# Tokens ahead of the dot products, and query weights in three pairs, in a one-core mixer and expert layer

## The chip, the cores and the metric

The kernel runs on one core of a Trainium2 chip. The metric is the time of one execution on the device in microseconds, the lower the better; three executions before the change gave the median that is shown below. One further execution was taken by the hardware profiler, and all rows below come from it.

## The reference, cut to what matters

One layer works on 256 tokens of width 2048. A mixer (two recurrent branches, merged and projected by `w_out`) gives the residual stream `h`. It is followed by a layer of experts, for which the change reorders work:

```python
f_lat = modulate(rmsnorm(h_lat, g_norm2[layer]), mod_l[3], mod_l[4])
h_lat = h_lat + mod_l[5] * peer_ffn(f_lat, ...)
...
q = (xb @ w_query).reshape(TOKEN_BLOCK, PEER_HEADS, 2, PEER_HALF)   # per block of 128 tokens
s = jnp.einsum('thsc,snc->thsn', q, sk)
sv, si = lax.top_k(s, PEER_TOPK)                                    # 16 of 128 keys, twice
cand = sv[:, :, 0, :, None] + sv[:, :, 1, None, :]                  # 256 sums, 16 of them kept
e_idx = ...                                                         # 16 experts per token and head
act = jax.nn.gelu(jnp.einsum('td,thkd->thk', xb, expert_u[e_idx]))
return jnp.einsum('thk,thkd->td', softmax(top_s) * act, expert_v[e_idx])
```

There are 2 tiles of 128 tokens, 8 heads and 16 experts per head. The kernel therefore has 2 x 8 x 16 = 256 rows: in one row, each of the 128 tokens of a tile has one expert. All is float32.

## The kernel before, in words

The program is written out by hand for each engine, in order, with semaphores between the engines. The function `peer` holds the end of the mixer and the experts.

**Output products and tokens.** `out_block(e)` on TensorE multiplies the mixer's result with a block of 512 columns of `w_out`; one product of 128x128x512 shows as two records in the trace. Blocks 0 and 1 do both token tiles, blocks 2 and 3 (`NP` is 4) the first tile, blocks 4 and 5 the second tile. `mixed_rows(e)` on VectorE adds each to `h`; `scaled` multiplies it by the norm's scale, `tokens(i)` sums the squares that ScalarE made and writes the normalised tile into `f[:, i]` in four pieces (L2028). TensorE transposes it (`transposes(i)`) for the query products. `gate2_vector` sums up one of the modulation vectors, which is stored to device memory by `store_gate2` and used at the end.

**Queries.** `first_query(i)` makes head 0 of tile i alone; `query_half(c, j)` makes half of head c for both tiles, and `query_scores(c)` the scores. ScalarE copies the results (`query_copy`, `score_copy`) at fixed rows of its own order. `select(i)` on VectorE picks the 16 experts of head i and releases their indices (L2095; L2119 for the two halves of head 0).

**Rows.** For row m, GpSimd gathers 128 rows of 8 KB of `expert_u` (u m) and of `expert_v` (v m), 1 MB each (L1779). VectorE makes the dot product of u m with the tokens (`dots`, L2192), ScalarE the gelu, VectorE the weight (L2162), ScalarE a diagonal matrix of it, and TensorE adds diagonal times v m (L2410, four products, eight records). There are five buffers for v (`NV`) and six for u; the first five u rows lie in the v buffers. So v m waits until TensorE has done row m - 5, or for m under 5 until dot m is done; from u 11 on, u m waits for dot m - 6. GpSimd goes through its gathers in one order, in which v is some ten rows behind u at first (`behind`): u0 to u7, v0 to v3, u8 to u14, v4, u15, v5, u16, v6, and so on.

**Query weights.** SP loads them in order into a ring of five 1 MB slots, each load (L262) as soon as its slot is free. A head's weights are two loads with 1 KB rows; `PAIRED` names heads whose weights come together with the next head's, as four loads with 2 KB rows, all of which the first of the two heads needs. The constants `FIRST_HALF_AT`, `FIRST_SCORES_AT` and `FIRST_COPY_AT` say at which rows of head 0 the products, scores and copies of head 2 stand, `SECOND_QUERY_AT` and its like where the second tile's first query stands.

The lines that set the order on VectorE, and where a pair's loads are planned, are:

```python
            dots(range(0, 4))
            mixed_rows(NP + 1)
            scaled_second()
            tokens(1)
...
            if c in PAIRED:
                done = query_done[c + 1]
                q_at += 2 * [[plan(w_q[:, u * QK:(u + 1) * QK, c * COLS:(c + 2) * COLS], next_slot(),
```

In the ring, the first two loads of head 2 take the slots of head 0's weights, which `first_query(1)` frees last.

Of the kernel before, what the change touches and what calls it, by code (L numbers as in the profile page):

```python
# [42 lines left out]
NKEYS, HEADS, TOPK = 128, 8, 16  # L43
NV, NDIAG = 5, 6
EARLY_HEADS = 2
PAIRED = (3, 5)
QK = 4
OUT_COLS = 512
NBOTH = 2
GROUP, LAG = 2, 4  # L50
FIRST_LAG, LAG_STEP = 10, 12
HALF_AT, SCORES_AT, COPY_AT = (2, 6), 9, 12
FIRST_HALF_AT, FIRST_SCORES_AT, FIRST_COPY_AT = (4, 6), 8, 11
PICK_AT, PICK_PIECES = 6, 3
EARLY_GROUP = 2
ROW_AT, ROW_COPY_AT = (0, 8), (6, 14)
SECOND_QUERY_AT, SECOND_SCORES_AT = 2, 4
SECOND_QUERY_COPY_AT, SECOND_SCORES_COPY_AT = 6, 9
TWO_PI_1 = 6.28125
TWO_PI_2 = float(np.float32(round((2 * np.pi - TWO_PI_1) * 2 ** 21) / 2 ** 21))  # L60
TWO_PI_3 = float(2 * np.pi - TWO_PI_1 - TWO_PI_2)
# [1551 lines left out]
def peer(nc, t, block, sem, w_ring, ident, mT, nT, scol, notfirst, units, load_unit, unit, unit_done, places, late_sems,  # L1613
# [21 lines left out]
    with ExitStack() as st:  # L1635
# [91 lines left out]
        @block.sync  # L1727
        def _(sp):
            sp.wait_ge(fin_used, mixer_done)
            sp.wait_ge(mods_out, 96)  # L1730
            for u in range(out_at[0][0] + RING, len(units)):
                slot = units[u][1]
                if slot < RING:
                    load_unit(sp, u)
                    if u == out_at[0][0] + RING:
                        for i in range(2):
                            sp.dma_start(h[:, i], t["x"][0, i * P:(i + 1) * P, :]).then_inc(x_in2, 16)
                else:
                    if slot == RING + len(held) - 1:
                        sp.wait_ge(hr_done, 1)  # L1740
                    sp.dma_start(held[slot - RING], units[u][0]).then_inc(held_in[slot - RING][0], 16)
            sp.wait_ge(q_full, NCH + 1)
            sp.dma_start(gf[0:1], t["g_final"].rearrange("(a n) -> a n", a=1)).then_inc(last_rows_in, 16)
            sp.wait_ge(mods_out, 128)
            sp.dma_start(gate2[0:1], mods_dram[0:1, 5 * D:6 * D]).then_inc(last_rows_in, 16)
            sp.wait_ge(fin_done, 1)
            sp.dma_start(t["out"][0, 0:P, :], h[:, 0]).then_inc(out_sem, 16)
            for c in (0, 2, 1, 3):
                cols = slice(c * 512, (c + 1) * 512)
                if c < 2:  # L1750
                    sp.wait_ge(fin_rstd, c + 3)
                else:
                    sp.wait_ge(fin_done, c)
                sp.dma_start(t["out"][0, P:2 * P, cols], h[:, 1, cols]).then_inc(out_sem, 16)
            sp.wait_ge(out_sem, 16 * 5)

        @block.gpsimd
        def _(pool):

            pool.wait_ge(fin_used, mixer_done)  # L1760
            pool.dma_start(scale2, mods_dram[0:1, 4 * D:5 * D].to_broadcast([P, D])).then_inc(scale_in, 16)
            pool.memset(mod_rows, 0.0).then_inc(rows_zero, 1)
            pool.wait_ge(rows_zero, 1)
            pool.dma_start(mod_rows[0:P:32], t["b_ada"][0, 5 * D:6 * D].rearrange("(j n) -> j n", j=4))\
                .then_inc(mods_out, 16)
            pool.dma_start(skn[:], t["peer_sub_keys"][0].rearrange("s n c -> n s c")).then_inc(sk_in, 16)
            pool.iota(iota16[:], pattern=[[1, K]], base=0, channel_multiplier=0,
                      allow_small_or_imprecise_dtypes=True).then_inc(iota_ready, 1)

            def store_gate2():  # L1770

                pool.wait_ge(mod_free, NG8 + 4)
                pool.dma_start(mods_dram[0, 5 * D:6 * D].rearrange("(j n) -> j n", j=4), mod_rows[0:P:32])\
                    .then_inc(mods_out, 16)

            def gather(m, table, row, landed):

                i, j = divmod(m, K)
                pool.indirect_dma_start(row, None, table,  # L1779
                                        bass.IndirectOffsetOnAxis(ap=eidx[:, i % 3, j:j + 1], axis=0))\  # L1780
                    .then_inc(landed, 16)

            def gather_u(m):

                if m < NV:
                    pool.wait_ge(last_used, m + 1)
                elif m == NV:
                    pool.wait_ge(out_full, NP + 1)
                elif m < NV + 3:
                    pool.wait_ge(out_full, len(parts))  # L1790
                elif m == NV + 3:
                    pool.wait_ge(h_ready, len(parts))
                elif m == NV + 4:
                    pool.wait_ge(hr_done, NP + 1)
                elif m == NV + 5:
                    pool.wait_ge(f_ready, 8)
                    store_gate2()
                else:
                    pool.wait_ge(u_used, m - NU + 1)
                gather(m, t["peer_u"][0], u_buffer(m), u_landed(m)[0])  # L1800

            def gather_v(m):

                if m < NV:
                    pool.wait_ge(u_used, m + 1)
                else:
                    pool.wait_ge(v_used, m - NV + 1)
                gather(m, t["peer_v"][0], vb[m % NV], v_in[m % NV])

            n_v = 0  # L1810
            for m in range(NI * K):
                if m % K == 0:
                    pool.wait_ge(idx_ready, m // K + (2 if m else 1))
                if m == K // 2:
                    pool.wait_ge(idx_ready, 2)
                gather_u(m)
                while n_v <= m - behind(m):
                    gather_v(n_v)
                    n_v += 1
            for m in range(n_v, NI * K):  # L1820
                gather_v(m)
            for c in range(2):
                cols = slice(c * 512, (c + 1) * 512)
                pool.wait_ge(y_used, c + 2)
                pool.tensor_tensor(f[:, 1, cols], h[:, 1, cols], gf[:, cols], ALU.mult).then_inc(gf_done, 1)

        @block.scalar
        def _(act):
# [85 lines left out]
            def weights(g):  # L1914
# [3 lines left out]
                for m in groups[g]:  # L1918
# [8 lines left out]
                    if m % K == (COPY_AT if i else FIRST_COPY_AT) and EARLY_HEADS + i < HEADS:  # L1927
                        score_copy(EARLY_HEADS + i)
                    if m == 0:
                        act.wait_ge(mods_out, 128)  # L1930
                    if m >= NDIAG:
                        act.wait_ge(v_used, m - NDIAG + 1)
                    act.activation(diag[:, m % NDIAG], ident[:], ACT.Copy, scale=wgt[:, i % 2, m % K:m % K + 1])\  # L1933
# [9 lines left out]
            for e in range(NP, len(parts)):  # L1943
                squares(e)
            root(1)
            token_copies(1)
            for g in range(NG):
                i, lo = divmod(groups[g][0], K)
# [28 lines left out]
        def _(v):  # L1977
# [9 lines left out]
                cols = slice(p * OUT_COLS, (p + 1) * OUT_COLS)  # L1987
                v.tensor_tensor(f[:, 0, cols], h[:, 0, cols], scale2[:, cols], ALU.mult).then_inc(hr_done, 1)

            def scaled_second():  # L1990

                v.wait_ge(h_ready, len(parts))
                v.tensor_tensor(f[:, 1], h[:, 1], scale2, ALU.mult).then_inc(hr_done, 1)

            def mixed_rows(e):

# [19 lines left out]
            def tokens(i):  # L2016

                v.wait_ge(sq2, 2 * (NBOTH + tile_done[i]))
                step(v.tensor_reduce(rss[:, i:i + 1], ssq[:, i], AX.X, ALU.add))
                step(v.tensor_scalar(rss[:, 2 + i:3 + i], rss[:, i:i + 1], 1.0 / D, EPS, ALU.mult, ALU.add))  # L2020
                v.reciprocal(rss[:, 2 + i:3 + i], rss[:, 2 + i:3 + i]).then_inc(rinv, 1)
                v.wait_ge(hr_done, NP + i)
                v.wait_ge(rstd2, i + 1)
                if i == 0:
                    v.wait_ge(vec_in[2], 16)
                for c in range(D // 512):
                    cols = slice(c * 512, (c + 1) * 512)
                    v.scalar_tensor_tensor(f[:, i, cols], f[:, i, cols], rss[:, 2 + i:3 + i], shift2[:, cols],  # L2028
                                           ALU.mult, ALU.add).then_inc(f_ready, 1)
                v.wait_ge(f_ready, (i + 1) * (D // 512))  # L2030
# [141 lines left out]
            def add_last_experts():  # L2172

                for c in range(4):
                    cols = slice(c * 512, (c + 1) * 512)
                    v.wait_ge(last_used, NV + c + 1)
                    step(v.tensor_tensor(ps[:, 4 + c, :], ps[:, 4 + c, :], gate2[:, cols], ALU.mult))
                    v.tensor_tensor(h[:, 1, cols], h[:, 1, cols], ps[:, 4 + c, :], ALU.add).then_inc(y_used, 1)

# [17 lines left out]
            mixed_rows(NP)  # L2197
            select_second_half()
            gate2_vector(KD - 1)
            dots(range(0, 4))  # L2200
            mixed_rows(NP + 1)
            scaled_second()
            tokens(1)
            v.wait_ge(late_sum, 3)
            v.wait_ge(mods_out, 112)
            v.tensor_tensor(mod_rows, ps[:, 7, :], mod_rows, ALU.add).then_inc(mod_free, 1)
            picking = iter(())
            for g in range(NG):
                i, lo = divmod(groups[g][0], K)
# [45 lines left out]
        def _(pe):  # L2255
            def out_block(e, ks=range(KD)):
# [6 lines left out]
                for k in ks:  # L2263
# [7 lines left out]
                    if k % QK == QK - 1 and k < KD - 1:  # L2271
                        if e < NBOTH:
                            last.then_inc(unit_done, 1)
                        elif e == NP or (e == NP + 1 and k < 2 * QK):
                            last.then_inc(last_used, 1)
                if ks.stop == KD:
                    last.then_inc(out_full, 1)
# [93 lines left out]
                last = pe.transpose(ps[:, 6, s * P:(s + 1) * P], skn[:, s], ident[:])  # L2371
            last.then_inc(sk_tr, 1)
            out_block(NP - 1)
            out_block(NP, range(0, UK))
            transposes(0)
            first_query(0)
            out_block(NP, range(UK, UK + 2))
            first_scores(0)
            out_block(NP, range(UK + 2, KD))
            out_block(NP + 1)  # L2380
            pe.wait_ge(late_used, 3 * KD)
            for j in range(4):
# [64 lines left out]
```

## Time and profile before

| What | Value |
|---|---|
| median of 3 runs | 2281.69 us (2279.8 to 2282.25) |
| the profiled execution's own time | 2281.66 us |
| its span, first to last instruction | 2279.8 us |
| TensorE busy | 1996.7 us (88%) |
| VectorE busy | 1368.4 us (60%) |
| GpSimd busy | 1056.0 us (46%) |
| ScalarE busy | 472.5 us (21%) |
| GpSimd's queue of gathers | 574.96 MB, 61.8% of the 16 transfer engines' span |
| SP's queue | 201.45 MB, 26.4% |

Busy shares are means over stages with different limits. The mixer takes the first 940 us or so; the experts' rows take the rest. A row of the views of the trace names the engine, the line of the kernel, the operation and what it writes and reads.

### The profile page before, as it was taken

The page shows a single profiled execution, that of the slowest core. Times are in us where ns is not written, and L with a number is a line of the kernel's source. Part 1 is how long each engine was busy: PE and PEld are TensorE (multiplying, and loading weights), DVE is VectorE, ACT ScalarE, POOL GpSimd, SP SyncE. Part 2 cuts the span into 40 slices and gives each one's busy share as a digit, 9 for nine tenths or more (in the row PEclk, how much of TensorE's full clock was granted, in tenths as well). Part 3 has the DMA queues.
Part 4 walks back from the last instruction along what each step waited for, and adds up shares of the span by engine and source line. Part 5 has one row for each costly group of instructions (what it writes and reads, how often), then busy time and mean ns, then how long its engine had stood idle before and what let it go on. Part 6 is the DMA issues. An engine that isn't in the chain of part 4 may idle for free.

```text
span 2279.8 us, 21374 instructions
## 1 busy us (share of the span) xinstructions
PE 1996.7 (88%) x7866; PEld 1111.6 (49%) x7866; DVE 1368.4 (60%) x2137; ACT 472.5 (21%) x1019; POOL 1056.0 (46%) x929
## 2 busy tenths in 40 slices
PE   6999999999999999798997998878877777777777
PEld 4443348888888864464553554423322222222222
DVE  5644864788873535866555556556656665665644
ACT  3117740344331000211110110111111011111011
POOL 0012323898991100345544555655555555555542
PEclk9999999999999999899999999999999999999999
DMA  9977885445558989899999999999999999999996
GB/s 343 337 228 209 298 314 176 136 145 148 147 147 297 377 320 364 340 380 416 421 420 414 422 418 421 421 422 421 422 421 422 421 422 421 422 422 422 421 421 276
DMA packets 241404, 787.22 MB, mean 345 GB/s; under 512 B 25578, under 2 KB 146610, under 8 KB 166162
## 3 DMA queue, kind: packets, MB, share of 16 engines
q0 software_dynamic: 83792, 574.96, 61.8%
q1 hardware_dynamic: 145828, 201.45, 26.4%
q10 hardware_dynamic: 11680, 9.44, 1.3%
q8 instruction: 63, 1.03, 0.2%
q14 instruction: 41, 0.34, 0.0%
HBM read 772.12 MB, written 9.47 MB: 343 GB/s over the span
## 4 chain that ended last, share of the span: by engine, by line
PE 45%; DMA 35%; POOL 11%; issue 3%; DVE 3%; SPq 2%; ACT 1%; ACTq 0%; DVEq 0%; POOLq 0%
DMA vb<-in_peer_v,eidx 33%; PE ps L2410 14%; PE ps L1363 9%; PE ps L2332 4%; PE ps L1574 4%; PE ps L1333 3%; PE ps L2269 2%; PE ps L1348 2%; PE ps L1603 1%; POOL vb L1779 1%; DMA w_ring<-in_w_ada 1%; PE ps L1308 1%; SPq L262 1%; POOL big L618 1%; POOL big L590 1%
## 5 line engine op out<-in xcount | busy, mean ns | idle before, releaser
L2410 PE MATMUL ps<-vb,diag 128*128 128x512 f32 x2032 | 935.7, 608 | 232.8 <-DMA vb<-in_peer_v,eidx 230.6
L2410 PEld LDWEIGHTS ps<-vb,diag 128*128 128x128 f32 x2032 | 375.9, 192 | 781.0 <-issue 401.2
L1779 POOL DMA_INDIRECT vb<-in_peer_v,eidx x256 | 405.7, 1585 | 517.5 <-PE ps L2410 501.8
L2192 DVE CUSTOM_DVE_ANT_0 nT<-nT,f 128x2048 f32<-128x2048 f32 x167 | 382.1, 2292 | 314.2 <-DMA nT<-in_peer_u,eidx 313.8
L1363 PE MATMUL ps<-nT,w_ring 128*128 128x256 f32 (+1 forms) x1472 | 381.6, 418 | 0.0
L1363 PEld LDWEIGHTS ps<-nT,w_ring 128*128 128x128 f32 x1472 | 276.8, 190 | 95.0 <-issue 65.8
L2192 DVE CUSTOM_DVE_ANT_0 mT<-mT,f 128x2048 f32<-128x2048 f32 x84 | 192.2, 2292 | 163.4 <-DMA mT<-in_peer_u,eidx 163.2
L1779 POOL DMA_INDIRECT nT<-in_peer_u,eidx x167 | 183.7, 1100 | 66.9 <-issue 50.3
L1953 ACT ACTIVATE gel<-hd 128x2 f32<-128x2 f32 (+1 forms) x130 | 26.2, 202 | 900.2 <-DVE hd L2192 900.2
L1779 POOL DMA_INDIRECT mT<-in_peer_u,eidx x84 | 97.2, 1157 | 31.9 <-issue 25.0
L1933 ACT ACTIVATE diag<-ident,wgt 128x128 f32<-128x128 f32 x256 | 90.9, 394 | 83.8 <-PE ps L2410 73.8
L2332 PE MATMUL ps<-fT,w_ring 128*128 128x256 f32 x448 | 102.6, 389 | 3.4 <-issue 2.6
L2332 PEld LDWEIGHTS ps<-fT,w_ring 128*128 128x128 f32 x448 | 87.7, 196 | 21.7 <-issue 9.8
L1574 PE MATMUL ps<-big,w_ring 128*128 128x256 f32 x384 | 83.5, 380 | 0.0
L1574 PEld LDWEIGHTS ps<-big,w_ring 128*128 128x128 f32 x384 | 73.0, 190 | 10.8 <-DVE big L1254 0.8
L1193 DVE TENSOR_TENSOR big<-big 128x512 f32<-128x512 f32 x32 | 37.2, 1162 | 56.8 <-ACT big L825 56.2
L1333 PE MATMUL ps<-nT,big 128*128 128x512 f32 x144 | 67.3, 603 | 0.8 <-ACT nT L725 0.8
L2162 DVE SCALAR_TENSOR_TENSOR wgt<-gel,sml,prob 128x2 f32<-128x2 f32 (+1 forms) x130 | 28.3, 218 | 49.3 <-ACT gel L1953 48.6
L2269 PE MATMUL ps<-w_ring,mT 128*128 128x512 f32 x128 | 55.1, 592 | 0.0
L1779 POOL DMA_INDIRECT vb<-in_peer_u,eidx x5 | 4.8, 962 | 105.4 <-DVE eidx L2119 103.1
L307 DVE SCALAR_TENSOR_TENSOR scores<-w_ring,scol,scores 128x2048 f32<-128x2048 f32 x15 | 35.3, 2351 | 26.9 <-DMA w_ring<-in_w_ada 26.6
L566 POOL DMA_DIRECT2D u_dram<-zu x64 | 33.7, 534 | 35.0 <-ACT zu L788 35.0
(418 smaller groups left out, 2155.6 us busy)
## 6 DMA issues: line engine op xcount, KB each, us to landing
w_ring<-in_w_ada SPq DMA_DIRECT2D x80, 1024.0 KB, 8.6
w_ring<-in_w_in SPq DMA_DIRECT2D x50, 1024.0 KB, 7.7
w_ring<-in_w_ada POOLq DMA_DIRECT2D x16, 1024.0 KB, 6.1
w_ring<-in_peer_w_query SPq DMA_DIRECT2D x16, 1024.0 KB, 23.1
w_ring<-in_w_proj_b SPq DMA_DIRECT2D x8, 1024.0 KB, 7.7
w_ring<-in_w_proj_a SPq DMA_DIRECT2D x8, 1024.0 KB, 8.4
w_ring<-in_w_out SPq DMA_DIRECT2D x8, 1024.0 KB, 6.3
vb<-in_w_out SPq DMA_DIRECT2D x5, 1024.0 KB, 14.4
```

Source lines behind the costliest of these rows:

```text
L307: ins = v.scalar_tensor_tensor(total, w, scol[:, k, 0:1], total, ALU.mult, ALU.add)
L1193: ins = tt(x, Ssb, rot[:, s % 2, r:r + 1].to_broadcast([P, 2, GS, NC]), ALU.mult)
L1333: last = pe.matmul(ps[:, acc_bank(b), :], w6[g][:, kb, b * P:(b + 1) * P], nT[:, k, :], start=(k == 0), stop=(k == KD - 1))
L1348: last = pe.matmul(ps[:, (a + j) % 2, 0:hi - lo], w[:, k % UK, j * P:(j + 1) * P], nT[:, k, lo:hi], start=(k == 0), stop=(k == KD - 1))
L1363: last = pe.matmul(ps[:, (a + j) % 2, 0:hi - lo], w[k // UK][:, k % UK, j * P:(j + 1) * P], nT[:, k, lo:hi], start=(k == 0), stop=(k == KD ...
L1574: last = pe.matmul(ps[:, bank, j * T:(j + 1) * T], w[:, k, j * P:(j + 1) * P], y[:, k], start=(k == 0), stop=(k == KW - 1))
L1779: pool.indirect_dma_start(row, None, table, bass.IndirectOffsetOnAxis(ap=eidx[:, i % 3, j:j + 1], axis=0))\
L1933: act.activation(diag[:, m % NDIAG], ident[:], ACT.Copy, scale=wgt[:, i % 2, m % K:m % K + 1])\
L2192: v.tensor_tensor_reduce(u_buffer(m), u_buffer(m), f[:, i // HEADS], 1.0, 0.0, ALU.mult, ALU.add, hd[:, i % 2, m % K:m % K + 1]).then_inc( ...
L2269: last = pe.matmul(ps[:, 4 * (p % 2) + i, :], mT[:, k, i * P:(i + 1) * P], w[:, k % QK, :], start=(k == 0), stop=(k == KD - 1))
L2332: last = pe.matmul(ps[:, 4 + c % 2, j * T:(j + 1) * T].rearrange("p (i n) -> p i n", i=2), w[k // per][:, k % per, at:at + P], fT[:, :, k, ...
L2410: last = pe.matmul(ps[:, 4 * tile + c, :], diag[:, m % NDIAG], vb[m % NV][:, c * 512:(c + 1) * 512], start=(r == 0), stop=(r == HEADS * K ...
```

## The change

Second tile's tokens: on VectorE the first four dots are moved behind the second tile's scaling and `tokens(1)`; the scaling is split into four pieces, three of which stand before the last block of the mixer is added. The store of the gate vector's row moves from GpSimd's queue to ScalarE's. TensorE does five instead of eight products of block 4 ahead of the first tile's transposes, and two of the rest between `first_query(0)` and `first_scores(0)`. Query weights: heads 2 to 7 are three pairs. The second tile's first query stands at row 6 instead of row 2, and head 2's products at rows 10 and 12, its scores at 14.

```diff
-PAIRED = (3, 5)
+PAIRED = (2, 4, 6)
-FIRST_HALF_AT, FIRST_SCORES_AT, FIRST_COPY_AT = (4, 6), 8, 11
+FIRST_HALF_AT, FIRST_SCORES_AT, FIRST_COPY_AT = (10, 12), 14, 15
-SECOND_QUERY_AT, SECOND_SCORES_AT = 2, 4
-SECOND_QUERY_COPY_AT, SECOND_SCORES_COPY_AT = 6, 9
+SECOND_QUERY_AT, SECOND_SCORES_AT = 6, 8
+SECOND_QUERY_COPY_AT, SECOND_SCORES_COPY_AT = 10, 13
...
-            sp.wait_ge(mods_out, 128)
+            sp.wait_ge(x_in2, 48)
...
-            def store_gate2():
-
-                pool.wait_ge(mod_free, NG8 + 4)
-                pool.dma_start(mods_dram[0, 5 * D:6 * D].rearrange("(j n) -> j n", j=4), mod_rows[0:P:32])\
-                    .then_inc(mods_out, 16)
...
-                    pool.wait_ge(hr_done, NP + 1)
+                    pool.wait_ge(hr_done, 2 * NP)
                 elif m == NV + 5:
                     pool.wait_ge(f_ready, 8)
-                    store_gate2()
...
                     if m == 0:
-                        act.wait_ge(mods_out, 128)
+                        act.wait_ge(x_in2, 48)
...
             root(1)
+            act.wait_ge(mod_free, NG8 + 4)
+            act.dma_start(mods_dram[0, 5 * D:6 * D].rearrange("(j n) -> j n", j=4), mod_rows[0:P:32])\
+                .then_inc(x_in2, 16)
             token_copies(1)
...
-            def scaled_second():
-
-                v.wait_ge(h_ready, len(parts))
-                v.tensor_tensor(f[:, 1], h[:, 1], scale2, ALU.mult).then_inc(hr_done, 1)
+            def scaled_second(p):
+
+                cols = slice(p * OUT_COLS, (p + 1) * OUT_COLS)
+                v.tensor_tensor(f[:, 1, cols], h[:, 1, cols], scale2[:, cols], ALU.mult).then_inc(hr_done, 1)
...
             gate2_vector(KD - 1)
-            dots(range(0, 4))
+            v.wait_ge(last_used, NV + 1)
+            for p in (*range(NBOTH), NP - 1):
+                scaled_second(p)
             mixed_rows(NP + 1)
-            scaled_second()
-            tokens(1)
+            scaled_second(NBOTH)
             v.wait_ge(late_sum, 3)
             v.wait_ge(mods_out, 112)
             v.tensor_tensor(mod_rows, ps[:, 7, :], mod_rows, ALU.add).then_inc(mod_free, 1)
+            tokens(1)
+            dots(range(0, 4))
...
-            out_block(NP, range(0, UK))
+            out_block(NP, range(0, 5))
             transposes(0)
             first_query(0)
-            out_block(NP, range(UK, UK + 2))
+            out_block(NP, range(5, 7))
             first_scores(0)
-            out_block(NP, range(UK + 2, KD))
+            out_block(NP, range(7, KD))
```

The rest of the diff counts the semaphores anew: `last_used` now counts three quarters of block 5 as well, and the tokens wait for eight scaled pieces.

## Rows read from the trace of the kernel before

**Rows 1.** The page: span, and transfer rate in 40 equal slices of it

```profile
span 2279.8 us, 21374 instructions
...
GB/s 343 337 228 209 298 314 176 136 145 148 147 147 297 377 320 364 340 380 416 421 420 414 422 418 421 421 422 421 422 421 422 421 422 421 422 422 422 421 421 276
```

**Rows 2.** Windows: each engine's busy time, then granted TensorE clock, transfer share, GB/s

```profile
998.00:1002.00 4.00, 4.00 (x31) 3.50 (x30) 3.90 (x6) 0.82 (x3) 0.00 (x0) 1.00 0.35 90
1002.00:1010.00 8.00, 5.96 (x14) 2.29 (x12) 8.00 (x9) 0.34 (x2) 6.92 (x4) 1.00 1.08 381
1012.00:1014.00 2.00, 2.00 (x6) 1.57 (x5) 0.71 (x2) 0.00 (x0) 1.70 (x2) 0.50 1.01 412
1500.00:2200.00 700.00, 528.07 (x1129) 206.28 (x1128) 413.96 (x660) 93.37 (x253) 371.80 (x279) 0.99 1.01 422
```

**Rows 3.** Timeline of TensorE: start, us, operation, tile, count, [idle before <-releaser]

```profile
914.52 7.03 PE L2269 MATMUL ps<-vb,mT 128*128 128x512 f32 x16
...
986.91 7.03 PE L2410 MATMUL ps<-vb,diag 128*128 128x512 f32 x16
993.78 7.31 PE L2301 MATMUL ps<-fT,w_ring 128*128 128x128 f32 x64
...
1010.60 8.83 PE L2332 MATMUL ps<-fT,w_ring 128*128 128x256 f32 x32 [2.64 <-issue]
...
1026.58 7.07 PE L2332 MATMUL ps<-fT,w_ring 128*128 128x256 f32 x32
...
1040.35 1.05 PE L2350 MATMUL ps<-skT,qT 128*128 128x128 f32 x8
```

**Rows 4.** Timeline of GpSimd: issues of u0, v0, v5 and u16

```profile
939.29 1.03 POOL L1779 DMA_INDIRECT vb<-in_peer_u,eidx  x1 [103.05 <-DVE eidx L2119]
...
955.96 1.91 POOL L1779 DMA_INDIRECT vb<-in_peer_v,eidx  x1 [0.30 <-issue]
...
990.78 0.94 POOL L1779 DMA_INDIRECT vb<-in_peer_v,eidx  x1 [3.04 <-PE ps L2410]
...
1002.16 2.24 POOL L1779 DMA_INDIRECT nT<-in_peer_u,eidx  x1 [10.44 <-DVE hd L2192]
```

**Rows 5.** Timeline of VectorE

```profile
950.34 2.29 DVE L2192 CUSTOM_DVE_ANT_0 vb<-vb,f 128x2048 f32<-128x2048 f32 x1
...
959.19 0.69 DVE L2002 TENSOR_TENSOR ps<-ps,nT 128x512 f32<-128x512 f32 x1
...
963.81 2.74 DVE L2028 SCALAR_TENSOR_TENSOR f<-f,rss,nT 128x512 f32<-128x512 f32 x4 [0.35 <-ACT rss L1850]
...
998.88 0.18 DVE L2095 CAST eidx<-ef 128x16 uint32<-128x16 f32 x1
...
1035.31 0.22 DVE L2162 SCALAR_TENSOR_TENSOR wgt<-gel,sml,prob 128x2 f32<-128x2 f32 x1 [22.59 <-ACT gel L1953]
```

**Rows 6.** Issue to landing: the gather of u0 (first), of v0 (second)

```profile
DMA to landing us min/median/max: 5.5/5.5/5.5
...
DMA to landing us min/median/max: 9.9/9.9/9.9
```

**Rows 7.** Queues from 1012 to 1046 us (q0 GpSimd's, q1 SP's): packets, MB, share

```profile
q0 software_dynamic: 1504, 11.01, 78.5%
q1 hardware_dynamic: 1509, 2.99, 23.2%
```

**Rows 8.** SP's query loads: issue, then two pairs of them with issue to landing

```profile
999.33 4.02 SPq L262 DMA_DIRECT2D w_ring<-in_peer_w_query  x4
...
L262 SPq DMA_DIRECT2D w_ring<-in_peer_w_query x2: 568/878/1188, 1001.5 to 1002.2; - x2
...
DMA to landing us min/median/max: 20.7/26.4/32.1
...
L262 SPq DMA_DIRECT2D w_ring<-in_peer_w_query x2: 1188/2028/2868, 1002.2 to 1003.4; - x2
...
DMA to landing us min/median/max: 32.1/37.3/42.6
```

More of the change, by code:

```diff
@@ L2021, in tokens @@
                 v.reciprocal(rss[:, 2 + i:3 + i], rss[:, 2 + i:3 + i]).then_inc(rinv, 1)
-                v.wait_ge(hr_done, NP + i)
+                v.wait_ge(hr_done, NP * (i + 1))
                 v.wait_ge(rstd2, i + 1)
@@ L2175, in add_last_experts @@
                     cols = slice(c * 512, (c + 1) * 512)
-                    v.wait_ge(last_used, NV + c + 1)
+                    v.wait_ge(last_used, NV + c + 2)
                     step(v.tensor_tensor(ps[:, 4 + c, :], ps[:, 4 + c, :], gate2[:, cols], ALU.mult))
@@ L2273, in out_block @@
                             last.then_inc(unit_done, 1)
-                        elif e == NP or (e == NP + 1 and k < 2 * QK):
+                        elif e >= NP:
                             last.then_inc(last_used, 1)
```

## Prediction

> **What bounds the kernel now.** I read the rate row first [rows 1]: from the twentieth slice on the transfers run at 420 to 422 GB/s until the last slice, whatever the engines do. This is the expert part, in which GpSimd fetches 256 u rows and 256 v rows of 1 MB. The windows say the same: 700 us at share 1.01 and 422 GB/s [rows 2]. One gather then takes 1.049 MB / 422 GB/s = 2.49 us and a pair (u and v of one rank) 4.97 us, while TensorE's row of four products takes 3.44 us (two in 7.03 us, overlapped by 0.15 us) [rows 3]. So from the first gather on, the end moves only when the transfers stand still, move other bytes, or start at another time. Next I looked for places where they stand still. There is one: the 4 us from 998 have share 0.35, so 4 x 0.65 = 2.6 us are empty [rows 2]. GpSimd's rows say why: v5 is issued at 990.78, and nothing until u16 at 1002.16, which waits for dot 10 [rows 4], behind the selection for head 1, whose index cast is at 998.88 [rows 5]. That hole is all that a better order can fill here; 0.2% of the time (4.6 us) is about what can be told from no change.
>
> **The change, tokens ahead of the dots.** Now VectorE runs four dots from 950.34 to 959.19, then the last mixed block, and the second tile's normalised pieces (L2028) from 963.81 [rows 5]. After the change, at 950.3: three scaled pieces of 0.69 us (as the 128x512 piece at 959.19) to 952.4; the block (two such operations) to about 954.2; the fourth piece and the gate row's sum to 955.6; sums and root 0.9 to 1.4 us (a root's table has to be loaded); pieces from about 957.0, ending 959.7. Splitting one 2048-wide scale into four costs 0.5 us, already in this sum. The tokens are 6.8 us earlier, and with them the query of head 1 and TensorE's first row: 986.91 [rows 3] becomes about 980. The selection for head 1 moves as far, so u16 is issued near 995.5, before the queue runs dry near 997: the hole is filled, **-2.6**.
>
> The price: the four dots now end at 962.0 to 968.6, and v0 goes into the buffer of u0, so it waits for dot 0. Before, v0 was issued at 955.96 and landed 9.9 us later, at 965.9 [rows 4, 6]. Alone, a gather lands 5.5 us after its issue (the first u row) [rows 6]; so v0 lands at 962.1 + 5.5 = 967.6: **+1.7** (0 to 3). Five products in place of eight ahead of the first tile's transposes bring the first selection and u0 (939.29 [rows 4]) forward by at most three products of 0.86 us (eight take 6.9 from 914.52 [rows 3]), 2.6 us, but this gain is swallowed: u0 to u7 are through before v0 may start, and v0's landing sets what follows. It counts for nothing unless v0 is in time.
>
> The store of gate2's row leaves GpSimd for ScalarE, behind the root and ahead of the token copies: one issue, hidden by TensorE, which wants the first diagonal only at 980, more than 10 us after. SP's changed wait comes hundreds of us later. Both at zero, and no transfer is added; uncovered, a lone transfer's 5.5 us at most.
>
> **The pairs, and the query moved from row 2 to row 6.** Sixteen loads stay sixteen, four of them with 2 KB rows in place of 1 KB. At 1002 to 1010, with two loads of 1 KB rows, the rate is 381 [rows 2]: 0.78 us lost. At 1012 to 1046, with 2.99 MB of 2 KB rows beside the gathers, (11.01 + 2.99) / 34 us = 412 [rows 7]: 0.8 us lost for 2.85 loads. Four loads gain 4 x (0.39 - 0.28) = 0.4; bounds 0 and 1.6; I take **-0.6**.
>
> What matters is when the pair for heads 2 and 3 lands. SP issues its loads in order; the first of the pair takes the slot that the second tile's first query frees, 5.55 us into that query (993.78 to 999.33 [rows 3, 8]). Head 2's products now need all four loads; they needed two. Rows 0 to 5 now come first. v5 is 13 gathers behind v0: 967.6 + 13 x 2.49 = 1000.0; row 5 ends at 1003.4, the query runs to 1010.6, and SP issues at 1009.0 and on. Before, the first load met the hole. Now it meets a full queue, and there the trace has a clear price: the loads issued at 1001.5, 1002.2 and 1003.4 landed after 20.7, 32.1 and 42.6 us, at 1022.2, 1034.3 and 1046.0 [rows 8]: 11.7 to 12.1 us each. SP's queue got 2.99 of 14.0 MB, 21% [rows 7]; at 88 GB/s a load takes 11.9 us. That is one 2 KB row for each 8 KB row of a gather, 2 in 10.
>
> The Trainium skill ("DMA: Bandwidth & Descriptors", SWDGE vs HWDGE vs iDMA) has each DMA engine round-robin between its queues and switch only at packets, preferably of up to 4096 bytes. By that rule two 2 KB rows would go to one 8 KB row, 4 in 12, a load would take 7.5 us and the sum below would be 2280 and not 2302; the rows speak for 2 in 10. It is the first rival.
>
> So the fourth load lands near 1009 + 3 (a lone gather's 5.5 less its 2.5 [rows 6]) + 4 x 11.9 = 1059.6. A second way to it: the gathers that row 10 does not gate are u16 to u25 and v6 to v14 (v15 needs row 10's buffer, and GpSimd is in order): 19 x 2.49 + 4 loads x 2.6 = 57.7 us after 1000.0. I take 1058. TensorE is ready for row 10 near 1026 (v9 is 8 gathers behind v5, half of them at 79% of the rate, so at 1022.6; and a row) and waits some 32 us there. That wait is free as long as transfers run; but at 1058 both streams end at once, and only the fifth load (2.5 us, to 1060.5) is left. Then, with nothing to hide them:
> first half of head 2's query, 8.83 us, as after the shorter wait at 1010.60, behind which the granted clock is 0.50, 1.2 GHz; at the full one the next takes 7.07, 6.9 net [rows 2, 3]; row 10, 3.44; v15 from issue to landing 5.5 and 0.15 of dispatch: 1058.0 + 17.9 = 1075.9, where an unbroken queue had it at 1063.0: **+12.9** (0 if the pair lands by 1045, 15 if it lands later than the gathers).
> Row 12 stands behind the second half: v17 comes 13.8 us behind v15 (6.9 and two rows), with only u26, v16, u27 and itself, 10.0 us, to fill it: **+3.8** (0 to 4).
> ScalarE's queue holds head 2's query copy at row 14 and score copy at row 15 ahead of the next gelu; VectorE waits for that gelu, as it did for 22.59 us at 1035.31 [rows 5]. So dot 22 ends only after row 13 (3.44), the scores (0.9 net [rows 3]), the way from TensorE over ScalarE to that row (1033.5, when the half of 1026.58 ends, to 1035.31: 1.8), the row's 0.2 and its own 2.2: 8.5 us behind row 12. u28 waits for it and lands 8.5 + 5.65 = 14.2 us behind row 12, where 8.2 (v17's 5.65 and one gather) would do: **+6** (0 to 7), v18 and what follows queued behind it on GpSimd.
> From there each v's buffer is free before its turn. Heads 4 to 7: a pair has 12 rows, some 60 us, for three loads of 12 us, and waits for nothing.
>
> Sum: 1.7 - 2.6 - 0.6 + 12.9 + 3.8 + 6.0 = +21.2. The profiled execution, 2281.66 us (its span and 1.9 around it), is the median of the runs to 0.03. I forecast **2302**, with 2293 to 2310 for this case.
>
> **The rivals.**
> *The pair lands in time.* Were the engines to share by bytes (SP a third, 141 GB/s, 7.5 us a load), the fourth load would land at 1009 + 3 + 30 = 1042, row 10 end near 1053, and v15 be in the queue before it is dry: none of the last three terms, 2281.7 + 1.7 - 2.6 - 0.6 = 2280. Against it: the 21% and the three landings 12 us apart [rows 7, 8]; for it, that no row shows four such loads behind a full queue. Chance 0.12.
> It is also what the rule of the Trainium skill's page "DMA: Bandwidth & Descriptors" above would do.
> *Half the stall.* The pair comes some 5 us ahead of the last gathers, or the dots run on: 8 of the 21 us, 2290. For it: the loads' start is known to 2 us only. Chance 0.14.
> *Faster.* The gather stream starts up to 2.6 us earlier and keeps it. The place is v0: if dot 0 ends by 958, v0 joins the queue without a hole; with the filled hole, -2.6 - 2.6 - 0.6 and no stall give 2275.9. It needs the four dots 4 us earlier than my sum of rows, and the pair by 1045. Chance 0.04.
> *Worse.* The wait at row 10 also delays head 3's selection beyond u32: over 2311. Chance 0.04.
> The forecast keeps 0.66.
>
> **Numbers.** Range 2286 to 2311: it holds the forecast and the half stall and leaves out the other 0.20. Faster 0.04, same 0.12, slower 0.84.
>
> **What would show it.** L2028's second tile near 957; dots 0 to 3 behind it; v0 near 962; no hole at 998; the first query of tile 2 near 1003; the pair's loads issued from 1009 and landing 12 us apart; a gap of some 30 us on TensorE ahead of row 10; the transfers' share near zero for some 12 us after about 1060, then two shorter dips. Wrong if the pair lands by 1045, or if the share stays full through 1060 to 1085: then the time is within 0.2% of before.

## The result, and the profile after

| | before | after |
|---|---|---|
| median of 4 runs each, on one chip | 2281.41 us (2279.8 to 2282.25) | 2311.05 us (2310.87 to 2311.26) |
| span of the profiled execution | 2279.8 us | 2309.2 us |

The ratio is 1.0133 [1.012, 1.0146]: slower by 29.6 us, where the forecast said 21.2. The page of the kernel after, with its span, the rate in 40 slices and the group of the query products (idle time ahead of it and what ended most of that are the last columns):

```profile
span 2309.2 us, 21380 instructions
...
GB/s 344 338 215 228 289 324 143 141 146 155 156 157 311 373 316 365 318 396 283 364 418 421 417 420 421 421 421 421 422 421 422 421 422 421 422 422 422 421 421 277
...
L2331 PE MATMUL ps<-fT,w_ring 128*128 128x256 f32 x448 | 103.4, 391 | 33.1 <-DMA w_ring<-in_peer_w_query 32.3
```

The nineteenth slice (1039 to 1097 us) fell from 416 to 283 GB/s and the twentieth from 421 to 364 [rows 1]; from the twenty-first on both kernels run at the full rate. So the loss lies ahead of 1155 us, and it can be counted in bytes: both kernels move the same bytes, so what one stretch moves less, divided by 421.5 GB/s (the rate of the full queue in both), is the time by which the end moves. Windows of the kernel after (columns as in [rows 2]):

```profile
900.00:1060.00 160.00, 119.77 (x428) 68.78 (x426) 107.41 (x180) 24.98 (x64) 61.26 (x41) 0.87 0.94 367
962.00:966.00 4.00, 3.22 (x9) 2.60 (x9) 4.00 (x5) 2.08 (x3) 2.96 (x2) 0.50 0.05 23
1002.00:1004.00 2.00, 2.00 (x4) 0.79 (x3) 2.00 (x4) 0.83 (x3) 1.70 (x2) 0.50 0.26 107
1018.00:1064.00 46.00, 13.41 (x34) 5.68 (x32) 9.63 (x11) 4.24 (x10) 15.75 (x12) 0.69 1.02 414
1060.00:1110.00 50.00, 44.21 (x136) 26.81 (x137) 12.14 (x25) 4.28 (x15) 13.17 (x10) 0.90 0.54 202
1066.00:1082.00 16.00, 16.00 (x50) 10.74 (x51) 0.00 (x0) 0.00 (x0) 1.87 (x2) 0.88 0.15 43
1090.00:1110.00 20.00, 20.00 (x54) 9.35 (x53) 12.14 (x25) 3.40 (x13) 9.43 (x6) 1.00 0.53 190
1500.00:2200.00 700.00, 532.05 (x1128) 207.79 (x1128) 421.38 (x690) 93.44 (x253) 371.01 (x279) 0.98 1.01 421
```

The same two long stretches of the kernel before:

```profile
900.00:1060.00 160.00, 142.33 (x522) 86.17 (x520) 110.50 (x181) 27.50 (x73) 62.65 (x45) 0.94 0.96 374
1060.00:1110.00 50.00, 44.35 (x121) 23.40 (x122) 29.34 (x59) 2.69 (x9) 27.21 (x21) 0.97 1.01 421
```

Up to 1060 us: (374 - 367) x 160 / 421.5 = 2.7 us behind. From 1060 to 1110: (421 - 202) x 50 / 421.5 = 26.0. Together 28.7 of the 29.6 us. TensorE's timeline shows why (start, us, operation, count, idle before and releaser):

```profile
980.90 13.90 PE L2409 MATMUL ps<-vb,diag 128*128 128x512 f32 x32
...
1009.65 7.31 PE L2300 MATMUL ps<-fT,w_ring 128*128 128x128 f32 x64
...
1065.79 9.21 PE L2331 MATMUL ps<-fT,w_ring 128*128 128x256 f32 x32 [32.28 <-DMA w_ring<-in_peer_w_query]
...
1081.71 7.07 PE L2331 MATMUL ps<-fT,w_ring 128*128 128x256 f32 x32
```

At row 10 TensorE waits 32.28 us for the pair's weights. The wait itself costs nothing here: through 1018 to 1064 the transfers run at share 1.02. What costs is the stretch behind it: at 1066 the gathers in the queue are through, and the next needs row 10. The last load that head 2 needs, as SP's issue and its time to landing, landed at 1018.0 + 47.6 = 1065.6 (above it the first, 1015.2 + 16.5 = 1031.7):

```profile
L262 SPq DMA_DIRECT2D w_ring<-in_peer_w_query x1: 368/368/368, 1015.2 to 1015.2; - x1
...
DMA to landing us min/median/max: 16.5/16.5/16.5
...
L262 SPq DMA_DIRECT2D w_ring<-in_peer_w_query x1: 10147/10147/10147, 1018.0 to 1018.0; - x1
...
DMA to landing us min/median/max: 47.6/47.6/47.6
```

GpSimd's timeline has the early part (u0, u7, v0, u8, u16) and the stall (v15 at 1078.71, v17 at 1092.48, u28 at 1100.29):

```profile
937.85 1.03 POOL L1773 DMA_INDIRECT vb<-in_peer_u,eidx  x1 [100.87 <-DVE eidx L2115]
...
954.74 0.94 POOL L1773 DMA_INDIRECT mT<-in_peer_u,eidx  x1 [0.30 <-issue]
...
962.74 2.75 POOL L1773 DMA_INDIRECT vb<-in_peer_v,eidx  x1 [7.06 <-DVE hd L2188]
...
972.75 1.91 POOL L1773 DMA_INDIRECT nT<-in_peer_u,eidx  x1 [0.30 <-issue]
...
1001.32 2.25 POOL L1773 DMA_INDIRECT nT<-in_peer_u,eidx  x1 [9.13 <-DVE hd L2188]
...
1078.71 0.94 POOL L1773 DMA_INDIRECT vb<-in_peer_v,eidx  x1 [41.41 <-PE ps L2409]
...
1092.48 0.94 POOL L1773 DMA_INDIRECT vb<-in_peer_v,eidx  x1 [8.16 <-PE ps L2409]
...
1100.29 2.75 POOL L1773 DMA_INDIRECT nT<-in_peer_u,eidx  x1 [6.87 <-DVE hd L2188]
```

VectorE: the second tile's pieces, dot 0, dot 8, the index cast for head 1, and the weight that waits for the gelu:

```profile
957.39 2.74 DVE L2024 SCALAR_TENSOR_TENSOR f<-f,rss,nT 128x512 f32<-128x512 f32 x4 [0.87 <-ACT rss L1843]
960.17 2.29 DVE L2188 CUSTOM_DVE_ANT_0 vb<-vb,f 128x2048 f32<-128x2048 f32 x1
...
982.88 2.29 DVE L2188 CUSTOM_DVE_ANT_0 nT<-nT,f 128x2048 f32<-128x2048 f32 x1 [4.34 <-DMA nT<-in_peer_u,eidx]
...
998.04 0.17 DVE L2091 CAST eidx<-ef 128x16 uint32<-128x16 f32 x1
...
1097.58 0.22 DVE L2158 SCALAR_TENSOR_TENSOR wgt<-gel,sml,prob 128x2 f32<-128x2 f32 x1 [55.83 <-ACT gel L1949]
```

The tokens are 6.4 us earlier (957.39 for 963.81 [rows 5]), close to the 6.8 forecast. But the index cast for head 1 is only 0.84 us earlier (998.04 for 998.88), and dot 8 waits 4.34 us for u8, which GpSimd issued only at 972.75, behind v0 to v3.

### The profile page after: what moved, and what is told of

It reads as the page before. It is cut to its first block, busy times and chain, and to the rows that moved or that the text cites. A ratio compares the mean times of both kernels' runs of the same rounds, so it can differ in the third digit from the quotient of the medians.

```text
span 2309.2 us, 21380 instructions
## 1 busy us (share of the span) xinstructions
PE 2003.1 (87%) x7866; PEld 1111.8 (48%) x7866; DVE 1367.6 (59%) x2140; ACT 472.7 (20%) x1019; POOL 1056.1 (46%) x928
## 4 chain that ended last, share of the span: by engine, by line
PE 43%; DMA 38%; POOL 11%; issue 3%; DVE 2%; SPq 1%; ACT 0%; ACTq 0%; DVEq 0%; POOLq 0%
DMA vb<-in_peer_v,eidx 33%; PE ps L2409 14%; PE ps L1363 8%; PE ps L2331 4%; PE ps L1574 4%; PE ps L2268 3%; PE ps L1333 3%; DMA w_ring<-in_peer_w_query 2%; PE ps L1348 2%; PE ps L1603 1%; DMA w_ring<-in_w_ada 1%; POOL big L618 1%; POOL big L587 1%; POOL vb L1773 1%; PE ps L1308 1%
## 5 line engine op out<-in xcount | busy, mean ns | idle before, releaser
L1773 POOL DMA_INDIRECT nT<-in_peer_u,eidx x167 | 190.3, 1140 | 73.5 <-issue 49.7
L1773 POOL DMA_INDIRECT mT<-in_peer_u,eidx x84 | 90.8, 1081 | 30.0 <-issue 25.3
```

The source lines that it names most:

```text
L1773: pool.indirect_dma_start(row, None, table, bass.IndirectOffsetOnAxis(ap=eidx[:, i % 3, j:j + 1], axis=0))\
```

## The experiments

My theory: the loss is the pair of heads 2 and 3, whose loads come behind a full queue of gathers, get one row for each row of a gather, and hold row 10 until the queue has run dry; the token part hardly matters. Rivals: the token part costs the time (v0 late, no hole for the loads); the pairing itself is slow (larger rows); the query's place; the transfer engines share in another way. The ratios are to the kernel before, run beside each kernel on the same chip. "Byte account" is the sum over the two long stretches, worked out as above.

**The tokens alone.** The constants of before in the kernel after:

```diff
-PAIRED = (2, 4, 6)
+PAIRED = (3, 5)
-FIRST_HALF_AT, FIRST_SCORES_AT, FIRST_COPY_AT = (10, 12), 14, 15
+FIRST_HALF_AT, FIRST_SCORES_AT, FIRST_COPY_AT = (4, 6), 8, 11
-SECOND_QUERY_AT, SECOND_SCORES_AT = 6, 8
-SECOND_QUERY_COPY_AT, SECOND_SCORES_COPY_AT = 10, 13
+SECOND_QUERY_AT, SECOND_SCORES_AT = 2, 4
+SECOND_QUERY_COPY_AT, SECOND_SCORES_COPY_AT = 6, 9
```

> The changed kernel with the pairs, head 2's rows and the second tile's query as they were before; the tokens ahead of the dots stay. By the account of the changed trace, the transfers are 2.9 us behind those of before up to 1060 us and lose the other 26 us in the stall for head 2's pair; if the two parts add, this runs at 2281.4 + 2.9 = 2284 (2282 to 2287). Rival A, the tokens' move itself pays and only the pair costs: 2279. Rival B, the tokens' move makes most of the loss, whatever the pairs: 2300 or more.

Measured 2293.15 us, ratio 1.0049 [1.0032, 1.0066]: some 9 us above what I expected. TensorE's timeline and a window of this kernel:

```profile
1027.10 9.53 PE L2331 MATMUL ps<-fT,w_ring 128*128 128x256 f32 x32 [28.73 <-issue]
```

```profile
900.00:1060.00 160.00, 124.98 (x484) 78.08 (x483) 97.51 (x169) 22.36 (x59) 51.89 (x37) 0.89 0.89 344
1032.00:1044.00 12.00, 12.00 (x44) 7.61 (x43) 0.00 (x0) 0.00 (x0) 1.87 (x2) 1.00 0.25 76
```

Byte account 160 x (374 - 344) / 421.5 = 11.4, measured 11.7. It has a stall of its own, 12 x 0.75 = 9 us: head 2's two loads of 1 KB rows, issued near 990, met a full queue and took 26 to 38 us to land (TensorE's row names no releaser, but these loads' own view has this wait of 28.73 us). Before, they met the hole at 998 [rows 2]. Without its hole, the old order of the weights stalls as well, so my theory was wrong in that the token part hardly matters.

**The constants alone.** The kernel before with the lines that the diff above removes.

> The kernel before with the three pairs, head 2's rows at 10 and 12 and the second tile's query at row 6; the dots stay ahead of the tokens. If the stall hangs on when that query frees the ring's slots, it is here too: the query after row 5 near 1008 to 1015, loads from 1013, the fourth landing near 1063, some 23 to 26 us without transfers: 2304 to 2308. Rival: the stall needs the tokens' move (the late v rows put it there); then 2282 to 2288.

Measured 2308.96 us, ratio 1.012 [1.01, 1.0141], just above the expected range; byte account 26.1. TensorE waits at row 10 as in the kernel after:

```profile
1064.67 9.14 PE L2332 MATMUL ps<-fT,w_ring 128*128 128x256 f32 x32 [29.90 <-DMA w_ring<-in_peer_w_query]
```

So the constants by themselves make nearly the whole loss. The two parts don't add (11.7 + 27.5 against 29.6), since both end in the same wait for head 2's weights (28.73, 29.90 and 32.28 us in the three kernels).

**Only the second query back at row 2.** The kernel after with `SECOND_QUERY_AT` and its three like it back at 2, 4, 6, 9.

> The changed kernel with only the second tile's query back at row 2 (its scores and copies back too); the pairs and head 2's rows stay. If the loads' start decides, they start near 993, the fourth lands near 1040 to 1045, row 10 is ready near 1033 and little is left of the three empty stretches: 2285 to 2290. Rival: the four loads and head 2's products at rows 10 and 12 cost it wherever the query stands: 2305 or more.

Measured 2289.43 us, ratio 1.0034 [1.0023, 1.0045]. SP issues the pair from 990.1 instead of 1015.2, and the wait at row 10 shrinks to 4.73 us:

```profile
1042.99 8.83 PE L2331 MATMUL ps<-fT,w_ring 128*128 128x256 f32 x32 [4.73 <-DMA w_ring<-in_peer_w_query]
```

```profile
1002.00:1010.00 8.00, 5.22 (x13) 2.20 (x12) 7.73 (x10) 0.54 (x2) 7.08 (x4) 1.00 1.02 412
1074.00:1082.00 8.00, 8.00 (x20) 3.61 (x19) 7.36 (x19) 2.57 (x10) 4.29 (x3) 1.00 0.33 110
```

The hole near 1002 is filled by the loads. What is left is the prediction's term for u28 by itself: u28 waits 6.87 us for its dot, behind the gelu, behind ScalarE's copies at rows 14 and 15; 8 x 0.67 = 5.4 us are empty at 1074, where 6.0 was forecast. The query's place thus carries some 22 of the 29.6 us (29.6 - 8.0).

**Head 2 not paired.** The kernel after with

```diff
-PAIRED = (2, 4, 6)
+PAIRED = (3, 5)
```

> The changed kernel with the pairs of before: head 2 needs two loads of 1 KB rows in place of four of 2 KB rows, at the same rows 10 and 12. If the queues share row for row (1 KB to 8 KB, 1 in 9), a load takes 22 us beside the gathers, two take as long as four of 2 KB rows did, and most of the stall stays: 2300 to 2308 (the three loads behind them fill part of it). Rival, sharing by bytes, or four 1 KB rows to one of 8 KB: two loads need 15 us, land near 1033, no stall: 2283 to 2288.

Measured 2301.23 us, ratio 1.0089 [1.0071, 1.0107]. Head 2 now needs two loads of 1 KB rows. Queues of this kernel from 1014 to 1054 us (packets, MB, share; q0 is GpSimd's, q1 SP's):

```profile
q0 software_dynamic: 1998, 14.53, 87.9%
q1 hardware_dynamic: 1955, 1.99, 14.5%
```

And of the kernel after from 1018 to 1064:

```profile
q0 software_dynamic: 2038, 14.79, 77.6%
q1 hardware_dynamic: 2130, 4.24, 24.4%
```

With 2 KB rows SP's queue gets 22% of the bytes, with 1 KB rows 12%, and each time the packets stand near one to one: nearly a row for a row. So two loads in 1 KB rows take about as long as four in 2 KB rows, and TensorE waits nearly as long (the row names no releaser, but the second load, issued at 1012.7, landed 44.6 us later, at 1057.3):

```profile
1057.45 9.40 PE L2331 MATMUL ps<-fT,w_ring 128*128 128x256 f32 x32 [28.50 <-issue]
```

The time is nevertheless 9.8 us below the kernel after. Behind the two loads others still moved 2.1 MB from 1058 to 1064, while row 10's query already ran, and the empty stretch is shorter by that. So pairing accounts for up to a third of the loss; the wait comes from standing behind a full queue, with either row size.

The rival of two rows to one came from the Trainium skill ("DMA: Bandwidth & Descriptors", SWDGE vs HWDGE vs iDMA), by which an engine takes its queues in turn and switches at packets of preferably up to 4096 bytes. The turns by packets agree with the trace. The estimate from the 4096 bytes, a third of the bytes for SP's queue with either row size, does not: SP's packets held one row each (4.24 MB in 2130, 1.99 MB in 1955), and its queue got 22% and 12%. The measurement decides.

**Slots that come free earlier.** The kernel after; from head 2 on, the ring moves on two slots, so that the pair no longer starts with the two that the second tile's first query frees last:

```diff
         for c in range(NFIN):
+            if c == 2:
+                n_slot[0] = (n_slot[0] + 2) % RING
             if c in PAIRED:
```

> The changed kernel whole, but the first pair is planned two slots further on, so that three of its four loads go to slots that are free by 980 us, and only the fourth waits for the second tile's first query. If it is SP's order and the late start of the loads that makes the stall, three loads are issued near 980 and fill the hole near 1003, the fourth lands near 1030, before row 10 is ready (1033): 2283 to 2286, some 26 us under the changed kernel. Rival, the stall comes from head 2's products standing at rows 10 and 12 and ScalarE's copies at rows 14 and 15: 2300 or more.

Measured 2278.85 us, ratio 0.9984 [0.9974, 0.9994]: 32 us below the kernel after, and better by 4 to 7 us than I expected. The loads are issued from 973.55 on, only the fourth as late as 1018.70, and that one landed after 16.2 us. Its TensorE timeline and windows:

```profile
1035.10 7.14 PE L2333 MATMUL ps<-fT,w_ring 128*128 128x256 f32 x32 [0.46 <-DMA w_ring<-in_peer_w_query]
```

```profile
1000.00:1010.00 10.00, 6.74 (x9) 2.90 (x10) 10.00 (x11) 1.03 (x4) 8.58 (x5) 0.54 1.02 423
1060.00:1110.00 50.00, 50.00 (x155) 28.55 (x154) 36.32 (x66) 9.45 (x26) 29.39 (x20) 1.00 1.01 418
```

Nothing of the change is taken back, only the order of the slots is another, and the wait at row 10 and the whole stall of 1060 to 1110 are gone. This shows the cause. I had expected the holes of the early part to cost more. The loads that now come early fill the second one (share 1.02 at 1000 to 1010; the kernel after has 0.79 at 1002 to 1010). The first stands ahead of them, the earliest being issued at 973.55, and is still there: share 0.32 at 962 to 966.

**The same slots without the tokens' move.** The kernel before, with the constants of after and the two lines above.

> The pairs-only kernel (dots ahead of the tokens, query at row 6, head 2 at rows 10 and 12) with the first pair in the free slots. It tells what the tokens' move is worth once the stall is gone. If the early loads fill the hole near 998 to 1002 and nothing else moves: 2279 (2278 to 2281), so that the tokens' move costs e5 about as much in its hole near 963 as it gives, and only gives with u8 to u10 ahead (e6). Rival, the tokens' move is what gives e5 its time: 2282 or more here.

Measured 2278.43 us, ratio 0.9987 [0.9977, 0.9996], the same as with the tokens first. With these slots the tokens' move by itself gives nothing. Whether u8 to u10 ahead of v0 to v3, as in two runs below, would gain as much without it was not run.

**The same slots, query at row 2.** As the last one, but with the second query at 2, 4, 6, 9 and head 2's products at rows 4 and 6.

> The kernel before (dots ahead of the tokens, second query at row 2, head 2's products at rows 4 and 6) with the three pairs in the free slots as in e5. Three loads issued by 986 fill the empty 2.6 us at 998 to 1002, the fourth is issued near 999, lands 12 us later and holds row 4 some 4 us at most: 2278 to 2280. Rival, the fourth load's wait turns into a stall as in the tokens-only run: 2285 or more.

Measured 2287.29 us, ratio 1.0024 [1.0014, 1.0033]; expected faster, so the rival was right. The fourth load is issued behind a full queue near 999 and head 2 stands six rows earlier:

```profile
1020.88 9.56 PE L2334 MATMUL ps<-fT,w_ring 128*128 128x256 f32 x32 [15.12 <-DMA w_ring<-in_peer_w_query]
```

```profile
1028.00:1038.00 10.00, 10.00 (x34) 5.86 (x33) 0.00 (x0) 0.00 (x0) 1.88 (x2) 1.00 0.16 43
```

10 x 0.84 = 8.4 us are empty in the profiled execution, which at 2291.41 us was the longest of ten; the median lost 6.0 us. With the pairs and these slots, the query at row 6 and head 2 at rows 10 and 12 are thus the better places (2278.43): there the constants cost nothing, and what made them dear in the kernel after were the slots.

**u8 to u10 ahead of v0 to v3.** The kernel after; GpSimd's order in `behind` changed, to test the early terms:

```diff
-        if m < NV + 2:
+        if m < 2 * NV:
             return m + 1
```

> The changed kernel with only GpSimd's order changed: u8 to u10 ahead of v0 to v3, the stall left in. This puts right what the forecast had too small: the transfers' hole near 961 to 967 goes, u8 lands before VectorE wants it, the selection for head 1 ends some 4 us earlier. If that is the whole of what the forecast missed, the kernel is 4 to 7 us under the changed one, 2304 to 2307, near the 2302 forecast. Rival, the miss lies in the stall: within 2 us of 2311.

Measured 2305.85 us, ratio 1.0115 [1.0095, 1.0135], 23.8 us above before by the medians, 21.2 having been forecast for the change. One of its four executions took 2311.52 us, so the times alone do not set it apart from the kernel after. The windows are of the shortest of the four:

```profile
900.00:1060.00 160.00, 118.09 (x425) 68.41 (x424) 106.36 (x179) 25.16 (x64) 59.66 (x41) 0.87 0.96 378
960.00:968.00 8.00, 7.22 (x25) 5.86 (x24) 7.96 (x11) 2.63 (x7) 7.09 (x4) 0.67 1.01 423
994.00:996.00 2.00, 2.00 (x6) 0.67 (x4) 2.00 (x3) 0.00 (x0) 1.18 (x1) 1.00 0.51 213
996.00:998.00 2.00, 1.45 (x4) 0.68 (x4) 2.00 (x4) 0.83 (x3) 1.70 (x2) 1.00 0.30 49
1060.00:1110.00 50.00, 50.00 (x163) 31.80 (x163) 17.97 (x41) 5.00 (x16) 18.09 (x14) 0.96 0.53 207
```

Up to 1060 it is 160 x (378 - 374) / 421.5 = 1.5 us ahead of before: the sum that I had forecast for the early part, -1.5, and that the kernel after misses by 4.2. But it does not come by the forecast terms. The first hole is gone (share 1.01 at 960 to 968). The second is not: u16 went out at 994.82, as forecast (995.5), yet from 994 to 1000 some 2.8 us are empty (the last of the three pieces has share 0.79). That the sum agrees is in part luck. From 1060 on it loses 25.4, nearly as the kernel after does (26.0).

**Both: earlier slots and u8 to u10 first.** The two diffs together.

> e5's kernel with GpSimd's order changed as well: u8 to u10 ahead of v0 to v3. If the empty 5 us near 961 to 967 are GpSimd standing at v0 behind the first dot, three gathers that wait for nothing fill them: 3 to 5 us under e5, 2279 to 2282. Rival, the start of the v rows bounds what follows and the u rows only change places with them: as e5, within 1 us.

Measured 2274.89 us, ratio 0.9975 [0.9966, 0.9985]: 4 us below the slots alone (2.9 by the means of ten executions each), faster than both kernels, and 36 us below the kernel after. No hole is left in these stretches:

```profile
900.00:1060.00 160.00, 145.66 (x535) 86.08 (x534) 107.46 (x181) 27.11 (x70) 66.43 (x46) 0.97 0.99 394
962.00:966.00 4.00, 3.92 (x18) 3.51 (x19) 4.00 (x3) 1.45 (x2) 3.39 (x3) 1.00 1.02 424
1060.00:1110.00 50.00, 49.28 (x148) 27.66 (x147) 37.12 (x68) 8.31 (x23) 32.12 (x21) 1.00 1.01 419
```

160 x (394 - 374) / 421.5 = 7.6 us ahead at 1060; the time gained 6.4.

**The cut of block 4 alone.** The kernel before with five products ahead of the first tile's transposes, then two, then the rest.

> The kernel before with only TensorE's block 4 cut at 5 and 7 in place of 8 and 10. The first index comes 1.4 us earlier, and so do the first gathers. If VectorE's work up to the selection for head 1 is not moved, the transfers only run dry earlier at 998: 2281.4, no change. Rival, the start is worth its time: 2280.

Measured 2283.02 us, ratio 1.0001 [0.9992, 1.0011]: no difference, as the prediction had it.

## Why the prediction was wrong in size and right in cause

| Term | forecast | measured |
|---|---|---|
| v0 late, hole at 998, 2 KB rows: 1.7 - 2.6 - 0.6 | -1.5 | +2.7 (up to 1060) |
| row 10 and v15 | +12.9 | 16 us at 43 of 421 GB/s: 14.3 |
| row 12 and v17, u28: 3.8 + 6.0 | +9.8 | 20 us at 190 of 421 GB/s: 11.0 |
| rest of 1060 to 1110 | none | 26.0 - 14.3 - 11.0 = 0.7 |
| after 1110 | none | 29.6 - 28.7 = 0.9 |
| sum | +21.2 | +29.6 |

**The stall** took the forecast course: the pair behind the full queue, loads some 11.3 us apart (three of them from 1031.7 to 1065.6), 32 us of waiting at row 10, both streams at their end together, then one long dip and a shorter one. Its two terms, 22.7, measured 25.3 in bytes; the empty shares alone (16 x 0.85 and 20 x 0.47) make 23.0.

**The step that failed is the early one: "+1.7" for v0 and "-2.6" for the hole.** It makes 4.2 of the 8.4 us by which the forecast was too low. The prediction took v0 to land a lone gather's 5.5 us after its issue, at 967.6, and let the selection for head 1, and with it u16, move as far as the tokens, 6.8 us. GpSimd is in order, and u8 stands behind v0 to v3; I had counted v0 alone. v0's issue at 962.74 took 2.75 us, as VectorE's dots ran beside it, and landed 7.4 us after its start, at 970.1; v1 to v3 followed, so u8 was issued at 972.75 and landed at 982.85, and dot 8, ahead of head 1's selection, waited 4.34 us for it. u16 went out at 1001.32 (forecast 995.5, before 1002.16 [rows 4]). So there were two holes: a new one at 962 to 966 with share 0.05, 3.8 us, and the old one, moved to 1002 with share 0.26 in its first 2 us. With u8 to u10 put ahead of v0, and nothing else changed, the first hole goes and the transfers are 4.2 us further at 1060. The "-2.6" failed even there: u16 went out as early as forecast, but the queue ran dry earlier too. What fills that hole in the runs above is loads of query weights that come early (the query at row 2, the earlier slots), and not the tokens' move.

**Later by 7 us.** The query behind row 5 began at 1009.65 and not at 1003.4, SP issued from 1015.2 (1009) and the last load landed at 1065.6 (1058 or 1059.6). That moved the stall without changing its length, since the gathers' end moved too.

**Two other statements that did not hold.** The prediction took the hole at 998 for all that a better order can fill; the kernel with both orders is 6.4 us below before. It read 420 to 422 GB/s in every slice from the twentieth to the last but one; two of them have 414 and 418 [rows 1]. Its sum, 2281.7 + 21.2, is 2302.9 and was given as 2302.

**What is open.** The other 4.2 us are the stall's two terms (1.4 and 1.2 us too small in bytes), 0.7 us elsewhere in 1060 to 1110 and 0.9 us after it. In that stretch the transfers were thin as well as few: share 0.54 stands beside 202 GB/s, that is 374 GB/s at full share, where 421 would be had. No run takes this apart; the kernel with u8 to u10 first shows it too (207 GB/s at 0.53).

**The rivals.** "In time" and "half the stall" needed a larger share for SP's queue or earlier loads; the packets one to one in two row sizes exclude the first, and the second is what the query at row 2 does. "Faster" needed v0 in time: in the kernel after it isn't, and the stall would have hidden it. "Worse" named another mechanism, the selection that u32 needs. u32 did wait 5.30 us for it, until 1122.16, but from 1118 to 1122 the transfers' share was 1.01, so this cost nothing. Of the costs put at zero, block 4's cut was run alone and shows nothing; ScalarE's store was not run alone.

## What to carry to other kernels

Where transfers are the bound, count the bytes of each stretch against the full rate: a wait of 32 us on the busiest engine cost nothing while the queue was full, and the 16 us behind it cost 14.3. A load of small rows that meets a full queue of large rows is paid nearly in rows, not bytes, so what matters is when its slot comes free: moving the ring by two slots was worth 32 us. And before an operation is moved ahead of a group on one engine, follow each in-order queue past the first item that it delays: here not v0 but u8, four places behind it.

## What the runs showed of the hardware

Two queues on the same transfer engines shared them nearly row for row: 2130 to 2038 packets with rows of 2 KB against 8 KB, 1955 to 1998 with 1 KB. A 1 MB load thus took about 11.3 us in 2 KB rows; in 1 KB rows two of them landed 25.5 and 44.6 us after their issue, beside gathers that take 2.49 us each when they have the engines to themselves.

GpSimd's issue of a gather took 0.93 to 1.14 us when VectorE ran no dot beside it (0.94 at 954.74 and at 1078.71), and 1.80 to 3.05 us when a dot, which reads two 2048-wide tiles, ran through its first microsecond (2.75 at 962.74, 3.02 at 985.45). The Trainium skill ("GPSIMD Engine Reference", Specifications) has the two engines share their interfaces to the on-chip memory, with contention when a VectorE instruction has two inputs there. For the dots the trace agrees, at up to 2.1 us an issue; a scaling with two inputs of only 512 columns, at 954.72, did not lengthen the issue at 954.74.

Behind the wait of 32.28 us at row 10 TensorE's granted clock was 0.50 (1.2 GHz) from 1066 to 1070, and half of head 2's query took 9.21 us. The other half, at 1081.71 and at the full clock (2.4 GHz), took 7.07.
